# Paired last blocks for the three heaviest experts of a top-4-of-32 MoE layer, one shared copy buffer, and a scatter straight from the result buffer

## The edit

The experts at places 3, 5 and 7 do their last 2, 4 or more blocks in pairs (their number is worked out from the block count; at least one block ahead of them stays single), and are given at least three blocks. In a pair TensorE does gate for block 1 and block 2, then up for both, then down for both; up is one pass of 256 columns. The second block has its own input, gate and product tiles (xTB, gcB, aTB; xTB and aTB are one buffer). For single blocks too: ScalarE's copies of gate and up now share one buffer, and the gate's transposes stand in the middle of up half 0. The indirect scatter reads the result buffer yv itself, and VectorE waits until the previous scatter has landed before it writes yv. The loops over experts are split in three on TensorE, ScalarE and VectorE: the first two experts, the three pairs of places 2 to 7 (with a loop of singles and a loop of pairs for the odd place), and the rest.

```diff
-        xg, xgc, xT_, gsb, usb, gc_, sg_, aT_, yv, ysb, G2H = [SMALL[:, DQ * i:DQ * i + DQ] for i in range(11)]
+        xg, xgc, xT_, gsb, gcB_, gc_, sg_, aT_, yv, xTB_, G2H = [SMALL[:, DQ * i:DQ * i + DQ] for i in range(11)]
...
+        usb = gsb
+        xTB = xTB_.rearrange("p (h q s) -> p h q s", h=2, q=Q)
+        gcB = gcB_.rearrange("p (j s) -> p j s", j=KT)
+        aTB = xTB_.rearrange("p (j s) -> p j s", j=KT)
...
                 pool.wait_ge(sem("yv_ready"), b1)
                 pool.wait_ge(sem("scattered"), b1 * 16)
                 settle(pool, "pool")
-                pool.tensor_copy(ysb, yv).then_inc(sem("ysb_ready"), 1)
-                pool.wait_ge(sem("ysb_ready"), b + 2)
-                settle(pool, "pool")
                 pool.indirect_dma_start(out=acc_dram, out_offset=bass.IndirectOffsetOnAxis(ap=gidx[:, 1:2], axis=0),
-                                        in_=ysb, in_offset=None, bounds_check=Q * T + P - 1, oob_is_err=True,
+                                        in_=yv, in_offset=None, bounds_check=Q * T + P - 1, oob_is_err=True,
                                         compute_op=ALU.add).then_inc(sem("scattered"), 16)
...
+            def act_one(b1):
                 act.wait_ge(sem("gate_done"), b1 * WQ + WQ - 1)
                 act.activation(gsb, bank[0][:, 0:DQ], ACT.Copy).then_inc(sem("gsb_ready"), 1)
                 act.wait_ge(sem("up_done0"), b1)
@@ -714,6 +720,42 @@
                 act.activation(sg_, gc_, ACT.Sigmoid, scale=ALPHA).then_inc(sem("sig_ready"), 1)
                 act.wait_ge(sem("up_done1"), b1 * WQ + WQ - 1)
                 act.activation(usb[:, P:DQ], bank[3][:, 0:P], ACT.Copy).then_inc(sem("usb_ready1"), 1)
+            def act_two(bs):
+                for b1, ps, g in zip(bs, (bank[0], bank[1]), (gc_, gcB_)):
+                    act.wait_ge(sem("gate_done"), b1 * WQ + WQ - 1)
+                    act.activation(gsb, ps[:, 0:DQ], ACT.Copy).then_inc(sem("gsb_ready"), 1)
+                    act.wait_ge(sem("gclip"), b1)
+                    act.activation(sg_, g, ACT.Sigmoid, scale=ALPHA).then_inc(sem("sig_ready"), 1)
+                for b1, ps in zip(bs, (bank[2], bank[3])):
+                    act.wait_ge(sem("up_done1"), b1 * WQ + WQ - 1)
+                    for hf in range(2):
+                        act.activation(usb[:, hf * P:(hf + 1) * P], ps[:, hf:DQ:2], ACT.Copy) \
+                            .then_inc(sem(f"usb_ready{hf}"), 1)
...
+            def down(s, a, ps, loads, b1, middle):
+                for hf in range(2):
+                    pe.wait_ge(sem(f"aT_ready{hf}"), b1)
+                    for i, k in enumerate(range(hf, KT, 2)):
+                        if hf == 0:
+                            pe.wait_ge(sem(f"down_loaded{s}_{k // 2}"), loads)
+                        middle(hf, i)
+                        for q in range(Q):
+                            ins = pe.matmul(ps[BS * q:BS * q + BS, 0:DQ], a[:, 4 * hf + i, :],
+                                            DOWN[s][:, k, DQ * q:DQ * q + DQ], start=(k == 0), stop=(k == KT - 1))
+                        if hf == 1:
+                            ins.then_inc(sem("down_done"), 1)
+            def one(s, loads, b1):
+                def turn_gate():
+                    pe.wait_ge(sem("gsb_ready"), b1)
+                    settle(pe, "pe")
+                    for h in range(2):
+                        ins = pe.transpose(bank[4][:, h * P:(h + 1) * P], gsb[:, h::2], ident)
+                    ins.then_inc(sem("gate_turned"), 1)
+                def turn_up(hf):
+                    pe.wait_ge(sem(f"usb_ready{hf}"), b1)
+                    if hf == 0:
+                        pe.wait_ge(sem("gclip"), b1)
+                    settle(pe, "pe")
+                    pe.transpose(bank[(5, 1)[hf]][:, 0:P], usb[:, hf * P:(hf + 1) * P], ident) \
+                        .then_inc(sem(f"up_turned{hf}"), 1)
+                pe.wait_ge(sem("xTb_ready"), b1)
+                for k in range(KT):
+                    loaded("gate", s, k, loads)
+                    for q in range(Q):
+                        ins = pe.matmul(bank[0][BS * q:BS * q + BS, 0:DQ], xT[:, k % 2, k // 2, :],
+                                        GATE[s][:, k, DQ * q:DQ * q + DQ], start=(k == 0), stop=(k == KT - 1))
+                    if k % 2:
+                        ins.then_inc(sem("gate_done"), 1)
+                for hf in range(2):
+                    for k in range(KT):
+                        if hf == 0:
+                            loaded("up", s, k, loads)
+                        if k == 4:
+                            (turn_gate, lambda: turn_up(0))[hf]()
+                        for q in range(Q):
+                            w = UP[s][:, k, DQ * q + hf:DQ * q + DQ:2]
+                            ins = pe.matmul(bank[2 + hf][BS * q:BS * q + BS, 0:P], xT[:, k % 2, k // 2, :],
+                                            w, start=(k == 0), stop=(k == KT - 1))
+                        if hf == 1 and k % 2:
+                            ins.then_inc(sem("up_done1"), 1)
+                    if hf == 0:
+                        ins.then_inc(sem("up_done0"), 1)
+                pe.wait_ge(sem("xg_ready"), b1 + 1)
+                rows_in()
+                down(s, aT, bank[6], loads, b1, lambda hf, i: turn_up(1) if hf == 0 and i == 1 else None)
+            def two(s, loads, bs):
+                b1, b2 = bs
+                def turn_gate(n):
+                    pe.wait_ge(sem("gsb_ready"), bs[n])
+                    if n:
+                        pe.wait_ge(sem("gclip"), b1)
+                    settle(pe, "pe")
+                    for h in range(2):
+                        ins = pe.transpose(bank[4 + n][:, h * P:(h + 1) * P], gsb[:, h::2], ident)
+                    ins.then_inc(sem("gate_turned"), 1)
+                def turn_up(n):
+                    pe.wait_ge(sem("usb_ready0"), bs[n])
+                    pe.wait_ge(sem("usb_ready1"), bs[n])
+                    pe.wait_ge(sem("gclip"), bs[n])
+                    settle(pe, "pe")
+                    for hf in range(2):
+                        pe.transpose(bank[4 + n][:, hf * P:(hf + 1) * P], usb[:, hf * P:(hf + 1) * P], ident) \
+                            .then_inc(sem(f"up_turned{hf}"), 1)
+                def next_rows(b):
+                    pe.wait_ge(sem("xg_ready"), b + 1)
+                    rows_in()
+                xs = (xT, xTB)
+                for n in range(2):
+                    pe.wait_ge(sem("xTb_ready"), bs[n])
+                    for k in range(KT):
+                        loaded("gate", s, k, loads)
+                        if k == 4:
+                            next_rows(b1) if n == 0 else turn_gate(0)
+                        for q in range(Q):
+                            ins = pe.matmul(bank[n][BS * q:BS * q + BS, 0:DQ], xs[n][:, k % 2, k // 2, :],
+                                            GATE[s][:, k, DQ * q:DQ * q + DQ], start=(k == 0), stop=(k == KT - 1))
+                        if k % 2:
+                            ins.then_inc(sem("gate_done"), 1)
+                for n in range(2):
+                    for k in range(KT):
+                        loaded("up", s, k, loads)
+                        if k == 4:
+                            turn_gate(1) if n == 0 else turn_up(0)
+                        for q in range(Q):
+                            ins = pe.matmul(bank[2 + n][BS * q:BS * q + BS, 0:DQ], xs[n][:, k % 2, k // 2, :],
+                                            UP[s][:, k, DQ * q:DQ * q + DQ], start=(k == 0), stop=(k == KT - 1))
+                        if k % 2:
+                            ins.then_inc(sem("up_done1"), 1)
+                        if k == 6:
+                            ins.then_inc(sem("up_done0"), 1)
+                next_rows(b2)
+                down(s, aT, bank[6], loads, b1, lambda hf, i: turn_up(1) if hf == 0 and i == 1 else None)
+                pe.wait_ge(sem("aT_ready1"), b2)
+                down(s, aTB, bank[5], loads, b2, lambda hf, i: None)
+            def bounds(e):
+                return pe.value_load(cum[0:1, bass.ds(e, 1)], min_val=0, max_val=MAXB - 1), \
+                    pe.value_load(cum[0:1, bass.ds(e + 1, 1)], min_val=1, max_val=MAXB - 1)
+            def singles(s, loads, first, end):
+                with pe.Fori(first, end) as b:
+                    one(s, loads, pe.snap(b + 1))
+            for s in range(2):
+                singles(s, 16, *bounds(s))
+            with pe.Fori(1, 1 + TWINS) as pr:
+                loads = pe.snap((pr + 1) * 16)
+                singles(0, loads, *bounds(pr * 2))
+                first, end = bounds(pr * 2 + 1)
+                mid = pe.value_load(mids[0:1, bass.ds(pr * 2 + 1, 1)], min_val=1, max_val=MAXB - 1)
+                singles(1, loads, first, mid)
+                with pe.Fori(mid, end, 2) as b:
+                    two(1, loads, [pe.snap(b + 1), pe.snap(b + 2)])
...
```

(138 more changed lines are left out.)

## The computation

```python
def moe(h, router_w, router_b, w_gate, b_gate, w_up, b_up, w_down, b_down):
    ...
    logits = (hf @ router_w + router_b).astype(jnp.float32)
    top_vals, top_idx = lax.top_k(logits, TOP_K)      # 4 of 32 experts, 512 tokens
    gates = jax.nn.softmax(top_vals, axis=-1)
    ...
    def expert_block(args):
        xb, e = args
        g = xb @ w_gate[e] + b_gate[e]                # D_MODEL = D_FF = 1024, float32
        u = xb @ w_up[e] + b_up[e]
        g = jnp.minimum(g, SWIGLU_LIMIT)
        u = jnp.clip(u, -SWIGLU_LIMIT, SWIGLU_LIMIT)
        a = g * jax.nn.sigmoid(SWIGLU_ALPHA * g) * (u + 1.0)
        return a @ w_down[e] + b_down[e]
    ...
    contrib = ybuf[dest].astype(jnp.float32) * g_s[:, None]
    y = jax.ops.segment_sum(contrib, tok_s, num_segments=T)
```

## Baseline

| what | value |
|---|---|
| time, median of 3 runs | 1616.15 us (1615.32 to 1617.51) |
| the profiled execution: its time, its span | 1616.54 us, 1614.7 us |
| PE (matmul) busy | 1426.7 us, 88% |
| PEld (weight load) busy | 903.2 us, 56% |
| VectorE, ScalarE, GpSimd busy | 591.7, 251.9, 324.4 us |
| chain that ended last | PE 57%, DVE 17%, DMA 17%, issue 3%, ACT 3% |
| L1053 up matmuls, 128 columns | x9984, 339.4 us busy |
| L1071 gate matmuls, 256 columns | x4992, 288.5 us busy |
| L1093 down matmuls, 256 columns | x4992, 312.3 us busy |

### One profiled run, no edit

One profiled execution on the slowest core, in us unless ns is written; L12 is line 12 of the kernel. 1 busy time (PEld: TensorE's weight loads), 2 busy tenths in 40 slices (PEclk: granted clock), 3 DMA queues, 4 the chain that ended last, 5 costly groups with the idle time before them and its releaser, 6 DMA issues.

```text
span 1614.7 us, 53886 instructions
## 1 busy us (share of the span) xinstructions
PE 1426.7 (88%) x22298; PEld 903.2 (56%) x22299; DVE 591.7 (37%) x1778; ACT 251.9 (16%) x730; POOL 324.4 (20%) x510
## 2 busy tenths in 40 slices
PE   5986879976777897999999999999999999988885
PEld 2553445644444554666666666666666666655552
DVE  1146796444447221233333332223333323222221
ACT  2132334522210000111111111111111111110100
POOL 1200000000002221222223222322222322321221
PEclk8998999998896897999999999999999999998997
DMA  9852110010045999797979799999999999999994
GB/s 367 308 215 105 53 53 1 1 53 17 14 161 239 375 416 415 270 412 277 412 281 412 280 410 407 402 412 402 402 410 410 411 412 412 411 412 416 411 414 133
DMA packets 88507, 477.14 MB, mean 296 GB/s; under 512 B 10612, under 2 KB 21848, under 8 KB 39256
## 3 DMA queue, kind: packets, MB, share of 16 engines
q1 hardware_dynamic: 72480, 454.49, 68.7%
q0 software_dynamic: 15568, 21.79, 6.2%
q10 hardware_dynamic: 424, 0.43, 0.1%
HBM read 462.11 MB, written 16.65 MB: 297 GB/s over the span
## 4 chain that ended last, share of the span: by engine, by line
PE 57%; DVE 17%; DMA 17%; issue 3%; ACT 3%; SPq 1%; DVEq 0%; POOL 0%; POOLq 0%; ACTq 0%
PE psum L1093 15%; PE psum L1071 14%; DMA W<-w_down 13%; PE psum L1053 7%; PE psum L795 7%; PE psum L859 3%; DMA W<-w_up 2%; PE psum L1079 2%; DVE SMALL L1514 2%; DVE SMALL L1509 2%; ACT SMALL L714 2%; DMA W<-w_in 2%; DVE W L1195 2%; DVE SMALL L1194 1%; DVE SMALL L1512 1%
## 5 line engine op out<-in xcount | busy, mean ns | idle before, releaser
L1053 PE MATMUL psum<-W,SMALL 128*32 128x128 f32 x9984 | 339.4, 280 | 10.7 <-DMA W<-w_up 10.7
L1093 PE MATMUL psum<-W,SMALL 128*32 128x256 f32 x4992 | 312.3, 390 | 24.1 <-DMA W<-w_down 17.9
L1071 PE MATMUL psum<-W,SMALL 128*32 128x256 f32 x4992 | 288.5, 383 | 26.9 <-issue 24.4
L1053 PEld LDWEIGHTS psum<-W,SMALL 128*32 128x32 f32 x9984 | 279.7, 109 | 47.6 <-DMA W<-w_up 14.4
L1071 PEld LDWEIGHTS psum<-W,SMALL 128*32 128x32 f32 x4992 | 161.7, 111 | 145.3 <-issue 43.9
L1093 PEld LDWEIGHTS psum<-W,SMALL 128*32 128x32 f32 x4992 | 147.0, 111 | 138.2 <-DMA W<-w_down 25.1
L1509 DVE TENSOR_TENSOR SMALL<-psum,biasT 128x256 f32<-128x256 f32 x78 | 33.1, 425 | 456.8 <-PE psum L1079 456.8
L795 PE MATMUL psum<-W 128*128 128x512 f32 (+1 forms) x384 | 168.8, 574 | 2.6 <-DMA W<-w_in 2.6
L492 POOL DMA_INDIRECT acc_scratch<-SMALL,gidx x78 | 124.5, 1596 | 73.3 <-POOL SMALL L489 65.3
L710 ACT ACTIVATE SMALL<-psum 128x256 f32<-128x256 f32 x78 | 30.0, 385 | 671.5 <-PE psum L1071 671.5
L477 POOL COPY SMALL<-SMALL 128x256 f32<-128x256 f32 x78 | 31.2, 401 | 444.4 <-PE psum L1027 438.8
(11 more groups left out here) (258 smaller groups left out, 1292.2 us busy)
## 6 DMA issues: line engine op xcount, KB each, us to landing
W<-w_up SPq DMA_DIRECT2D x128, 1024.0 KB, 28.7
W<-w_gate SPq DMA_DIRECT2D x128, 1024.0 KB, 25.2
W<-w_down SPq DMA_DIRECT2D x128, 1024.0 KB, 23.5
W<-w_ada SPq DMA_DIRECT2D x12, 2048.0 KB, 13.4
W<-w_in SPq DMA_DIRECT2D x5, 2048.0 KB, 7.6
W<-w_out SPq DMA_DIRECT2D x1, 4096.0 KB, 13.1
W<-x SPq DMA_DIRECT2D x4, 512.0 KB, 15.1
W<-x SPq DMA_DIRECT2D x1, 2048.0 KB, 7.8
```

The costliest lines, as they stand in the source:

```text
L1053: ins = pe.matmul(bank[2 + hf][BS * q:BS * q + BS, 0:P], xT[:, k % 2, k // 2, :], w, start=(k == 0), stop=(k == KT - 1))
L1071: ins = pe.matmul(bank[0][BS * q:BS * q + BS, 0:DQ], xT[:, k % 2, k // 2, :], GATE[s][:, k, DQ * q:DQ * q + DQ], start=(k == 0), stop=(k = ...
L1093: ins = pe.matmul(bank[6][BS * q:BS * q + BS, 0:DQ], aT[:, 4 * hf + i, :], DOWN[s][:, k, DQ * q:DQ * q + DQ], start=(k == 0), stop=(k == K ...
```

## Forecast, written ahead of the run

TensorE was taken to pace the experts from about 640 to 1200 us, with DMA closing the run. Gains of 9, 3.5 and 0.6 less costs of 3, 1.5 and 0.5 make 8 us: 1608 us, range 1601 to 1616.

## On the chip

New time over old: 1.0077, so slower.

The changed kernel takes 1627.05 us (median of 4 runs, 1624.99 to 1633.11), the kernel before 1615.74 us in the same comparison: 1.0077 times the time, with a 95% interval of 1.0047 to 1.0107. It is 11.3 us slower. The profiled execution took 1633.11 us (span 1631.3), the slowest of the four.

What follows compares the result with a forecast made beforehand.

Steps and rivals of the forecast that it cites:

- all new loops: Additional loops around the experts: about four entries at 0.7 us each, 3 us lost.
- the late scatter: In pairs, the second result waits for the first one's scatter, 3.9 us to landing; with VectorE's next input shift, 1.5 us lost.
- TensorE's time ahead of about 900 us is handed on to the end: What TensorE saves in the first three heavy experts should reach the end nearly whole, though DMA closes the run.
- a pair saves 1.5 us: In the heavy experts, a pair takes 23.8 us against 25.3 for two singles; six pairs gain 9 us.
- earlier transposes and the last scatter without a copy give about 4 us: Earlier gate transposes save 0.1 us in each of 35 singles, 3.5 us; no copy in the last scatter saves 0.6 us.
- The strongest way to the other side: Late pair results and new loop entries stop TensorE some 3 us, nine to twelve times: about 1625 us, chance 0.11.

## Review

### Why the prediction was wrong

The kernel was forecast 8 us faster and is 11.3 us slower. The main cause is one the sum had priced at 3 us for all new loops: the jump back at the end of the three-pair loop. TensorE's code between its target and the jump went from 512 matmuls to 896, each with its weight load. The two jumps stopped TensorE for 6.89 and 7.37 us, where the kernel before had 1.0 us, and the clock at half speed afterwards stretched the next 64 gate matmuls from 3.64 to 6.6 us each time. That is about 9 us a jump, 18 us in all; the shorter blocks and the pairs gave part of it back. With two ordinary blocks in place of each pair, and so no paired work at all, the kernel took 1631.6 us with stops of 7.06 and 7.05 us; with the pairs and their loop taken out it took 1611.0 us. The 20.6 us between these two are the loops and their code alone. The stretch of the heavy experts, from the gate load of the expert at place 4 to that of place 11, says the same in the profiled executions: 297.1 us before, 315.4 in the changed kernel, 317.0 with two ordinary blocks in place of each pair, 295.2 without pairs and loop.

Taking away the jumps alone, by writing out TensorE's loop, brought back only 4.4 us (1622.7 us, 312.1 in that stretch), because a second cause then came out: the late scatter, told below.

Point by point:

- That TensorE's time ahead of about 900 us is handed on to the end: held. From the gate load of the expert at place 11 to the first store of the output it takes 703.2 us before, 699.8 after, 700.6 without pairs, 698.7 with TensorE's loop written out; the kernels differ in what came ahead.
- That a pair saves 1.5 us: nearly. It took 24.0 us against 25.3 for two singles of before, 1.3 us less, and there were six pairs, as forecast; but the singles themselves became shorter (12.52 us instead of 12.67), so beside them a pair saves 1.0 us, 6 us in six pairs.
- That earlier transposes and the last scatter without a copy give about 4 us: held in sum, though no run parts the two. With the pairs and their loops taken out and the other edits kept the kernel took 1611.0 us against 1615.7, ratio 0.9972 (0.9957 to 0.9988).
- That new loops cost 0.7 us an entry, 3 us in all: this step failed. The figure was a mean of 29 waits of the kernel before (20.9 us), at entries and at jumps back over 512 matmuls, and the sum had no term for a jump back over more code, nor for the low clock behind a stop. Entries into code that follows cost 0.94 to 1.33 us (0.94 after the third heavy expert); the jumps back over the longer body cost 7. Each stop has one packet of instructions landing in it, in 686 to 687 and 771 to 772 us in the changed kernel, about 4 us before TensorE goes on. From 640 to 920 us 27 such packets landed there, one in 10 us on average, so that one lies in a stop proves little by itself; but there was none in the kernel before and none in the kernel without pairs. With TensorE's loop written out 22 landed, and the stop was gone (0.43 us), so it takes the jump as well. That the stop is the fetch of the code at the jump's target is read from this; no run shows what fills the 4 us behind the packet. The Trainium skill says in "Runtime: NRT & Kernel Launch", section "Instruction fetch mechanics", that a taken branch whose target isn't held forces a fetch by DMA before execution can go on; the trace agrees as far as a packet lands in each stop, and the stops were 6.9 to 7.4 us under full weight traffic.
- That the late scatter costs 1.5 us in all: this failed too, by size. A row that summarised landings gave 3.9 us at the median; with the pairs taken out the median is 8.4 us and the longest 10.0, and in the kernel before itself the next DMA issue behind a scatter issued at 916.09 us came at 925.38, by the profile's account held until that scatter had landed, 8 to 9 us. Behind a pair loop the next weights are being loaded at full rate, and VectorE waited 10 us for the first result's scatter, and stood about 2.5 us more before it took up the next block. In the changed kernel TensorE's own stops hid two of these waits, and the third made it 3.06 us late. With TensorE's loop written out, all three came out as stops of 4.0 to 4.4 us with the clock at half behind them, and the kernel still took 1622.7 us. That run is why two causes have to be named. With the copy put back and the loops left as they are, the kernel took 1629.2 us, 1.0074 times the kernel before against 1.0077: the scatter alone is not the main cause.
- The strongest way to the other side was named (stops at new loops and late results), at 1625 us, with a chance of 0.11. That this is near the 1627 measured is luck: it counted nine to twelve stops of some 3 us, and the trace has two of 7 us and one of 3. Its own terms, 30 us of stops against 13 us of gains, also come to about 1633 us and not to 1625.

Left open: whether the pairs can pay at all. With TensorE's loop written out and the copy put back into a buffer of the pairs, the kernel took 1620.5 us, 1.0013 times the kernel before in the same comparison (0.9993 to 1.0033), with new waits of 8.5 us of that buffer's making. Whether the pairs and their loops would cost more than they gain without these waits isn't shown; a copy buffer of its own didn't fit and wasn't tried. How much code the loop may hold before the stop appears was only bracketed: 512 matmuls did not show it, 896 and 1024 did.

### What to carry to other kernels

Count the code between the target of a jump back and the jump, on the engine that sets the pace, before adding a body to an outer loop: a stop of 7 us and a slow clock behind it outweighed what six pairs gained here. Price a wait for a DMA by its landing in the traffic at that moment, not by a summary row. And when a buffer is dropped so that a producer waits for a transfer instead of a copy, look for the place where two results follow each other closely.

### What the runs showed of the hardware

- Under 380 to 426 GB/s of weight loads, a jump back of TensorE over 896 or 1024 matmuls stopped it for 6.9 to 7.4 us (5.9 us in one case, with the copy put back); over 512 matmuls 1.0 us.
- With TensorE's loop written out, TensorE stopped for 4.14 us up to 691.31; the granted clock read 0.84 from 688 to 692 us, 0.50 from 692 to 696 us (1.2 of 2.4 GHz), 0.80 in the next 4 us and 1.00 from 700 on.
- An indirect scatter of 128 KB landed 2.6 to 10.0 us after its issue (median 8.4) in the kernel without pairs; the same row of the changed kernel reads 3.8 at the median while one issued at 681.84 us held VectorE until 691.60.
